# Last expert's rows transposed inside the preceding down product; the sample tile's gate products begun by halves; more products that nobody reads

**Profiler page.** The page is one execution under the profiler, slowest core; times in us unless marked ns, Lnnn a source line. Parts: engine busy times, 40 slices in busy tenths (PEclk is TensorE's granted clock), DMA queues, the critical chain, the costliest instruction groups (busy, mean ns, idle before and its releaser), DMA issues.

```text
span 686.5 us, 11111 instructions
## 1 busy us (share of the span) xinstructions
PE 658.6 (96%) x3924; PEld 566.6 (83%) x3924; DVE 568.3 (83%) x807; ACT 399.4 (58%) x506; POOL 251.9 (37%) x184
## 2 busy tenths in 40 slices
PE   8999999998999988998999999999999999998996
PEld 5899999998998978964778888888888888766885
DVE  5499999996876464467599999999999999968785
ACT  7331242227264031237689999999999999762323
POOL 1131578978438330025133333333333332310101
PEclk9999999999999999989999999999999999999999
DMA  9631422112019354298699999999999999775211
GB/s 295 200 133 24 153 100 87 62 63 73 1 62 315 119 191 147 92 357 315 232 350 388 376 362 381 376 371 382 391 392 398 385 399 401 297 287 186 77 61 62
DMA packets 53392, 160.35 MB, mean 234 GB/s; under 512 B 7210, under 2 KB 28906, under 8 KB 42843
## 3 DMA queue, kind: packets, MB, share of 16 engines
q1 hardware_dynamic: 39761, 138.70, 54.0%
q10 hardware_dynamic: 9346, 11.61, 5.1%
q0 software_dynamic: 4240, 9.44, 3.8%
HBM read 145.65 MB, written 19.69 MB: 241 GB/s over the span
## 4 chain that ended last, share of the span: by engine, by line
PE 75%; DVE 12%; issue 6%; DMA 3%; ACT 2%; POOL 2%; ACTq 0%; POOLq 0%; SPq 0%; DVEq 0%
PE bank L676 71%; PE bank L680 3%; DVE ring_parts L1510 1%; DVE front L1837 1%; DVE front L1838 1%; DVE z L1477 1%; DMA scratch<-h_rows,sorted_tok 1%; DMA uext<-expert_rows 1%; DVE front L1864 1%; POOL z L2457 1%; DMA sext<-in_ple_norm_g 1%; POOL grs L2450 1%; ACT front L2280 1%; DVE z L1658 1%; DVE ring_parts L1380 1%
## 5 line engine op out<-in xcount | busy, mean ns | idle before, releaser
L676 PE MATMUL bank<-ring_parts,hT_high 128*128 128x256 f32 (+1 forms) x748 | 114.3, 297 | 0.0
L2510 POOL DMA_INDIRECT expert_rows<-scratch,cur_code x32 | 47.4, 1481 | 179.7 <-issue 131.7
L676 PEld LDWEIGHTS bank<-ring_parts,hT_high 128*128 128x128 f32 x748 | 101.0, 190 | 4.0 <-DVE ring_parts L1380 0.2
L1510 DVE TENSOR_TENSOR ring_parts<-ring,catT_parts 128x2048 fp32r<-128x2048 f32 x42 | 94.1, 2280 | 0.0
L1349 DVE SCALAR_TENSOR_TENSOR bank<-uext,cpar,bank 128x512 f32<-128x512 f32 x116 | 86.9, 749 | 0.0
L2096 ACT ACTIVATE catT_parts<-ring 128x2048 fp32r<-128x2048 f32 x42 | 80.6, 1920 | 0.0
L2350 POOL TENSOR_TENSOR ring_parts<-ring,ring_parts 128x2048 fp32r<-128x2048 f32 x11 | 51.7, 4701 | 60.1 <-ACT ring_parts L1912 60.1
L1695 DVE TENSOR_TENSOR ring_parts<-ring,down_high 128x2048 fp32r<-128x2048 f32 x30 | 69.2, 2305 | 4.2 <-ACT down_high L2194 2.3
L676 PE MATMUL bank<-catT_parts,xT_odd 128*128 128x512 f32 x256 | 65.5, 399 | 0.0
L676 PE MATMUL bank<-down_high,cv_parts 128*128 128x512 f32 x240 | 61.1, 395 | 1.3 <-DVE cv_parts L1688 1.3
L2194 ACT ACTIVATE down_high<-ring 128x2048 fp32r<-128x2048 f32 x30 | 57.6, 1920 | 0.0
(11 more groups left out here) (352 smaller groups left out, 1370.3 us busy)
## 6 DMA issues: line engine op xcount, KB each, us to landing
ring<-in_w_expert_down SPq DMA_DIRECT2D x32, 1024.0 KB, 5.3
ring<-in_w_expert_gate SPq DMA_DIRECT2D x22, 1024.0 KB, 5.4
ring<-in_w_expert_up SPq DMA_DIRECT2D x22, 1024.0 KB, 7.9
ring<-in_w_in SPq DMA_DIRECT2D x12, 1024.0 KB, 7.0
z<-in_w_expert_gate SPq DMA_DIRECT2D x10, 1024.0 KB, 5.4
z<-in_w_expert_up SPq DMA_DIRECT2D x10, 1024.0 KB, 8.0
ring<-in_w_out SPq DMA_DIRECT2D x4, 1024.0 KB, 5.0
ring<-in_w_ple_gate SPq DMA_DIRECT2D x4, 1024.0 KB, 8.5
```

The lines of the kernel that those rows point to most:

```text
L676: return nc.tensor.matmul(out, lhsT, rhs, start=start, stop=stop, skip_group_check=True)
L1510: V.tensor_tensor(parts(s), slot(s), high.rearrange("p (a n) -> p a n", a=2), ALU.subtract).then_inc(S["w_lo"], 1)
L2510: G.indirect_dma_start(moe_d, bass.IndirectOffsetOnAxis(ap=cur_code[0:r, par:par + 1], axis=0), yout[0:r, par, :], None, bounds_check=2 * ...
```

**Starting point.**

| | before |
|---|---|
| median of 3 runs | 688.92 us (688.11, 688.92, 692.47) |
| span of the profiled execution, first to last instruction (its own figure; no other time is given for it) | 686.5 us |
| mean granted TensorE clock of it | 0.986 |
| busy: PE, PEld, DVE, ACT, POOL | 96%, 83%, 83%, 58%, 37% |
| chain that ended last, by engine | PE 75%, DVE 12%, issue 6%, DMA 3%, ACT 2%, POOL 2% |

**Computes.**

```python
def hier_moe(h, ...):                      # 32 experts, two picked for each token
    hid = silu(einsum('td,edf->tef', t, w_gate)) * einsum('td,edf->tef', t, w_up)
    hid = hid * combine[..., None]
    y = einsum('tef,efd->td', hid, w_down) # 256 hidden columns, 1024 outputs
...
x = x + hier_moe(rmsnorm(x, norm2_g), ...)
ple = rmsnorm(p @ w_ple, ple_norm_g)
x = x + ple * sigmoid(x @ w_ple_gate)      # w_ple_gate is 1024 x 1024
...
y = rmsnorm(x, final_norm_g)
```

**Change tried.** The transposes of the last expert's hidden rows (`hid_T(*LAST)`) are issued within the three-part down product of the expert before, ahead of its third part. The last down product writes banks 2 and 3, and the wait for the copies of banks 5 and 6 is taken out of `down_plain`. ScalarE evicts the last expert's transposed rows ahead of the copies of the expert before. The sample tile is handled by halves: transposes of half 0, products of k = 0 and 1, transposes of half 1, products of k = 2 and 3, transposes of tile 1, products of k = 4 to 7; VectorE alternates sum and low part of each half. The unread products are 84 and then 6, in bank 7, where 74 were in bank 3.

```diff
@@ down_plain
+                out = pair(2 if last else 5)
...
-                else:
-                    pe.wait_ge(S["y_ready"], 2 * e)
                 for a in range(2):
                     for k in range(2):
-                        m = mm(bank[5 + a][:, :], hidT[:, par, k, :], slot2(down_slot(q))[:, k, a * 512:(a + 1) * 512],
+                        m = mm(out[a][:, :], hidT[:, par, k, :], slot2(down_slot(q))[:, k, a * 512:(a + 1) * 512],
                                k == 0, k == 1)
...
-            def down(i, q):
+            def down(i, q, ahead=False):
...
                     if which == 2:
+                        if ahead:
+                            hid_T(*LAST)
                         pe.wait_ge(S["dn_lo"], turn)
...
-                (down_plain if plain(*before(i, q)) else down)(*before(i, q))
+                if plain(*before(i, q)):
+                    down_plain(*before(i, q))
+                else:
+                    down(*before(i, q), ahead=isinstance(i, int) and (i, q) == LAST)
...
-            hid_T(*LAST)
             down_plain(*LAST, last=True)
...
-            def x2_T(n):
+            def x2_T(n, halves=(0, 1)):
...
-                else:
+                elif 0 in halves:
                     pe.wait_ge(S["y_ready"], 2 * NE)
-                for a in range(2):
+                for a in halves:
...
-            def gate_first(half):
-
-                for k in range(4 * half, 4 * half + 4):
+            def gate_first(ks):
+
+                for k in ks:
...
-            idle_products(74, 3)
-            x2_T(0)
+            idle_products(84, 7)
+            x2_T(0, (0,))
+            idle_products(6, 7)
...
-                    gate_first(0)
+                    gate_first((0, 1))
+                    x2_T(0, (1,))
+                    gate_first((2, 3))
                     x2_T(1)
-                    gate_first(1)
+                    gate_first((4, 5, 6, 7))
                     continue
...
@@ VectorE: x2_first() did both halves, then x2_out_first() both; each now takes its half a
-            x2_first()
-            x2_out_first()
+            for a in range(2):
+                x2_first(a)
+                x2_out_first(a)
             x2(1)
             gate_low(3)
...
@@ ScalarE: y_copy
-                    A.activation(yout[:, par, a * 512:(a + 1) * 512], bank[5 + a][:, :], ACT.Copy).then_inc(S["y_ready"], 1)
+                    A.activation(yout[:, par, a * 512:(a + 1) * 512], bank[a + (2 if last else 5)][:, :],
+                                 ACT.Copy).then_inc(S["y_ready"], 1)
...
+            hid_plain(*LAST)
             y_copy(*before(*LAST))
-            hid_plain(*LAST)
             gate_high_part(0)
             y_copy(*LAST, last=True)
```

More of the change, by code:

```diff
@@ L1783, in x2, with x2_first, x2_out_first @@
                                        ALU.add).then_inc(S["x2_done"], 2)
-            def x2_first():
+            def x2_first(a):
                 i, r = ORDER[0], rows(ORDER[0])
[L1787 to L1802, removed]
+                dve.wait_ge(moe_in[0] if a else S["first_in"], 16)
+                cols = slice(a * 512, (a + 1) * 512)
+                then(V.scalar_tensor_tensor(x1(i, a), yin[0:r, 0, cols], gates[0:r, i, 0:1], x1(i, a),
+                                            ALU.mult, ALU.add))
+                V.scalar_tensor_tensor(x1(i, a), yin[0:r, 1, cols], gates[0:r, i, 1:2], x1(i, a),
+                                       ALU.mult, ALU.add).then_inc(S["x2_done"], 1)
+            def x2_out_first(a):
+                high, low = gate_parts(0, a)
+                if a:
+                    dve.wait_ge(S["x2T_high"], 1)
+                else:
+                    dve.wait_ge(S["x2T_low"], 1)
+                    dve.wait_ge(S["rp_out"], 16)
+                V.tensor_tensor(low, quads(0, a), high.bitcast(F32), ALU.subtract).then_inc(
+                    S["hlo_sb"] if a else S["x2_low0"], 1)
             def x2_out(n):
```

**Predicted.** The prediction took one chain to bound the kernel where the change acts: last down product, copies, scatter, sample-tile fetch, sum and transposes, then TensorE. Gains of 0.9 + 0.7 = 1.6 us gave 687.3 us, range 685.6 to 689.6 us.

**Effect.** Run time stayed within half a per cent, up by 0.48%.

| | before | after |
|---|---|---|
| median of 20 runs of each | 688.15 us (684.73 to 692.47) | 691.49 us (688.79 to 694.08) |
| ratio after to before | | 1.0048, 95% interval 1.0028 to 1.0068 |
| profiled execution: time; span | not given; 686.5 us | 691.49 us; 689.7 us |
| busy: PE, DVE, ACT, POOL | 658.6, 568.3, 399.4, 251.9 us | 658.6, 568.0, 399.3, 256.7 us |

The account below looks back on a forecast made before the run.

Parts of the forecast that it names:

- within 1%: Whole kernel: time within 1% of the kernel before, chance 0.96; faster or slower by over 1% had 0.02 each.
- The last matmuls start 1.3 us earlier: Last down product: with transposes inside the preceding product and their eviction first, its matmuls start about 1.3 us earlier.
- The last copy comes 1.2 us earlier: End of last down product: final copy about 1.2 us earlier, unless the 1.9 us gate-weight conversion holds ScalarE.
- 0.9 us of that are passed on through scatter and fetch: Last scatter and sample-tile fetch: 0.3 us lost to DMA engines shared with weight loads, 0.9 us gain passed on.
- The clock gives back 1.7 us: 622 to 632 us: clock of 0.83 loses 1.7 us, mostly regained by halves; tile 1's sum eats 1.0, net 0.7.
- The strongest way to the slower side: Sample tile: clock falls anyway, half 0's products at half speed, VectorE slips 1.5 us, later products cost 1.2: 691.6 us.

**Why the prediction was wrong.**

The prediction was 687.3 us, within 685.6 to 689.6 us, 1.6 us faster than before; the kernel took 691.49 us and was 0.48% slower (0.28% to 0.68%). The chance given to "within 1%" was right, the direction and the range were not.

**The main cause.** In the changed kernel GpSimd's last two operations of the expert stage begin while VectorE runs a subtraction of gate weights, two 128x2048 SBUF tensors in and 2.29 us long, and they don't end before it does: its copy of the last expert's codes took 2.16 us, not 0.19, and its issue of the last scatter 2.75 us, not 0.92. What brought this about was small. ScalarE's new order, the eviction of the last expert's transposed rows ahead of the copies of the expert before, delayed those copies by 0.21 us, and with them GpSimd by 0.22 us; VectorE's subtraction came 0.05 us earlier. So the code copy, which had started 0.10 us ahead of the subtraction, started 0.17 us behind it, and the last scatter, late by that, met the next subtraction. (This chain is read from the traces; no run changed ScalarE's order alone.) With VectorE made to wait for the code copy ahead of its first subtraction (and for the scatter ahead of its second, a wait that released nothing), the same changed kernel took 687.31 us, 0.9961 of the kernel before (0.9936 to 0.9987); GpSimd's operations were back at 0.19 and 0.97 us. With one more such subtraction put into the kernel before, and nothing of the change, GpSimd's last three operations took 2.65, 1.45 and 3.02 us instead of 0.91, 0.19 and 0.92, and in the traced execution the sample tile's product came 3.58 us later; the time was 1.0016 of the kernel before (0.9996 to 1.0037), which by itself doesn't decide.

Point by point, with times counted from a fixed point, the start of the subtraction for the preceding expert's down matrix:

- *The last matmuls start 1.3 us earlier.* Right. They went from 6.27 to 4.88 us, 1.39 us.
- *The last copy comes 1.2 us earlier if the conversion of gate weights on ScalarE doesn't hold it.* Right in direction and a little more: 1.50 us.
- *0.9 us of that are passed on through scatter and fetch.* This is the step that failed. The prediction took the way from last copy to scatter as fixed at the scatter's own time, plus 0.3 us for full DMA engines, and left out what stands between: GpSimd's code copy, a register load and branches behind it (1.98 us from the copy's end to the issue's start), and the wait for VectorE's subtractions. It also took the eviction put first as a gain alone. Instead of 0.9 us sooner the scatter was issued 2.68 us later. With VectorE made to wait for GpSimd, the last expert in its new order and the sample tile unsplit, the scatter was issued 0.90 us sooner than before, the first half's sum began 0.29 us sooner and the second half's 0.69 us: of 1.50 us, 0.60 go on GpSimd's way from the code copy to the issue, and some more in transfer and fetch. So without the wait for VectorE the term would have been nearly right, though 0.6 of its loss lies ahead of the issue and not where the prediction put it.
- *The clock gives back 1.7 us, of which tile 1's late sum eats 1.0 us: 0.7 us.* In the changed kernel nothing came of it: the granted clock was 0.83 from 622 to 632 us, as before. TensorE had stood for 4.61 us between the unread products and the first transposes, a gap made by the later fetch; in the three traced kernels with the split in which it stood for 1.29 to 2.49 us there, the clock of that stretch was 1.00. With the split and the last expert as before, the sample tile's product was copied out 0.55 us sooner, 0.18 of it there before the split could act. With the scatter on time, the kernel with the split had its product copied out 0.28 us sooner than the kernel without. So the clock did come back as forecast, but net of all it was worth 0.3 to 0.4 us, not 0.7; TensorE waited 1.54 us for VectorE's sum of tile 1, where the prediction had 1.0.
- *The strongest way to the slower side: the clock falls anyway, half 0's products run at half speed and everything behind slips, 691.6 us.* The number was met, mostly by another way. Those products did run at half speed and VectorE's sum of tile 1 slipped, but behind the first sum of the sample tile the changed kernel lost only 0.71 us (14.16 to 14.87 us up to the copy of its product). The 2.75 us ahead of that came with the late scatter, 2.68 us behind already at its issue.

The trace of the kernel before held the warning. It shows 32 code copies, lengths in ns as minimum, median and maximum:

```profile
L2486 POOL COPY cur_code<-codes x32: 178/1592/1979, 339.1 to 608.1; 128x1 int32 x18, 128x1 int32<-128x1 int32 x14
```

and, one expert earlier than the last:

```profile
594.77 4.48 DVE L1510 TENSOR_TENSOR ring_parts<-ring,catT_parts 128x2048 fp32r<-128x2048 f32 x2
...
598.07 1.97 POOL L2510 DMA_INDIRECT expert_rows<-scratch,cur_code  x1 [4.98 <-issue]
...
600.04 0.19 POOL L2486 COPY cur_code<-codes 128x1 int32<-128x1 int32 x1
```

That issue started under two such subtractions, which ended at 599.25, and ended 0.79 us behind them, at 600.04; the same issue took 0.91 us when VectorE was free. Over the whole trace of the kernel before, 28 of the 32 code copies began under a subtraction of two 128x2048 tensors, took 1.45 to 1.98 us and ended 0.04 to 0.05 us behind it; 29 of the 32 issues began under one and ended 0.79 to 0.87 us behind it. The two engines had met in this way at nearly every expert, off the chain that ended last; the last two code copies and the last two issues were among the few that went free. The changed kernel's last scatter also ended 0.79 us behind a subtraction (614.73 and 613.94), and so did two scatters, 610.45 behind 609.66 and 616.76 behind 615.97, when one more subtraction was put into the kernel before.

The Trainium skill, "SBUF — State Buffer", section "SBUF: two separate sides", says why: VectorE and GpSimd share a port pair which whichever starts first gets for its whole instruction, and a VectorE operation with two SBUF inputs takes it against a GpSimd operation that reads SBUF. This case's traces agree where VectorE starts first, the 2.16 us copy of 128x1 numbers above all. Where GpSimd started first they don't show VectorE held: the subtraction that began 0.10 us behind the 0.19 us code copy took 2.29 us as always, and one that began 0.02 us behind a 0.92 us issue took 2.30 us. The same section tells of a DMA issued by GpSimd that seems blocked because its descriptors can't be written while VectorE runs an operation in a 2-port perf mode. Here the issue was held too, 2.75 us against 0.92 when free, but by a subtraction with two SBUF inputs; which access of the issue waits, no run here shows.

What stays open: how often the kernel before itself loses this race at its last expert. Its code copy was 0.10 us ahead of the subtraction in the one trace, and its 20 runs spread over 7.7 us; no trace of a slower one was taken. The same holds for the kernel with a wait for the last scatter alone, ahead of VectorE's second subtraction: five of its six runs took 691.46 to 694.84 us (ratio of all six 1.0061), and the traced one, in which the scatter was not held, took 687.01 us.

**What to carry to other kernels.**

Where GpSimd issues the transfer on the critical path, look at what VectorE runs at that moment: here a slip of GpSimd by 0.22 us against VectorE cost it about 2 us on each of two operations, though both engines had slack by their busy shares. Give the small GpSimd operation the right of way by a wait on VectorE's side, where VectorE has room: VectorE waits until the code copy is done. An odd duration in the old trace (a one-column copy that takes 1.59 us at most experts and 0.19 us at others) asks for its cause before work is moved near it.

**What the runs showed that was not expected.**

- A GpSimd operation that meets a VectorE subtraction of two SBUF tensors doesn't share, it waits, and its end is set by the subtraction's end to within some hundredths of a us: code copies 0.04 us behind it (610.00 and 609.96 in the changed kernel), scatter issues 0.79 us behind it, or up to 0.87. Even an issue that meets only the last 0.18 us of a subtraction is held (611.25 behind 610.46, with the two waits on VectorE). It waits for the subtraction it met and not for the next: with the added subtraction, an issue ended at 610.45 while the next subtraction, begun at 609.58, was still running.
- A semaphore that GpSimd raises in the instruction after a scatter let VectorE start 0.02 us behind the start of the scatter's issue (610.47 and 610.45), 0.90 us ahead of its end; it can't guard the issue.
- From the end of the code copy to the start of the last issue GpSimd needed 1.75 to 2.14 us in every trace in which the rows were ready, with a register load and branches between.
